# Dividing the first attention's exponentials by their sums on ScalarE instead of VectorE

## The chip, the cores and the metric

The kernel runs on one core of a Trainium2 chip. The metric is the device time of one execution in microseconds (us). The time of a kernel is the median of several runs.

## What is computed

A block of a network over 512 tokens of width 1024, followed by two layers of a second network. Everything is in float32 (products on TensorE are split in high and low parts, three passes each). The change lies in the first block's mixer, in its attention, and in nothing else. Cut to that, the reference is:

```
def chunked_attention(q, k, v, rel_bias):          # 512 tokens in 8 chunks of 64; 8 heads of width 64
    ...
    scores = jnp.einsum('bnqhd,bnkhd->bhnqk', q, kb).astype(jnp.float32) * (ATT_HEAD_DIM ** -0.5)
    ...
    scores = scores + bias[None, :, None, :, :]
    ...
    scores = jnp.where(valid[None, None, :, None, :], scores, jnp.finfo(jnp.float32).min)
    p = jax.nn.softmax(scores, axis=-1).astype(v.dtype)
    out = jnp.einsum('bhnqk,bnkhd->bnqhd', p, vb)
```

A softmax row is computed as exp(s - max) divided by the sum of these exponentials. Because of the causal mask, the row block of query tokens 128i to 128i+127 needs only the first (i + 1) x 128 keys, so a head has four row blocks (i = 0 to 3) of 128, 256, 384 and 512 columns, 1280 columns in all.

## The kernel before

The program is written engine by engine, by hand: each engine has its own list of instructions, which it takes strictly in order, and the lists meet at semaphores. `x.wait_ge(*at("exp", (u, 3)))` waits for an event with that name, and `.then_inc(*up("exp", (u, 3)))` raises it. No scheduler moves anything. A head is called u, from 0 to 7. Heads alternate between two halves of every buffer and between PSUM banks 0 to 2 and 3 to 5.

What happens to one head, in the order of its data:

- VectorE (DVE in the profile) copies the head's queries into `qm` (`one_head`, L1390), and TensorE makes the scores from it (`scores`, L2041), the four row blocks in the order 2, 0, 1, 3.
- VectorE adds scale and bias, writes the row to `pr`, and takes the negated row maximum (`biased_max`, L1404, L1408, L1412).
- ScalarE (ACT) replaces each row block by its exponentials and leaves their sums in `small` (`exps`, L839).
- VectorE waits for the last of the four, makes the reciprocals of the four sums in one instruction (L1418) and multiplies each row block by its reciprocal in place (`normalise`, L1421).
- TensorE transposes the ten 128 x 128 blocks into PSUM (`turn`, L2054), ScalarE copies them to `pt` (`keep_transposed`, L848, four copies), and TensorE multiplies them with the values (`weigh`, L2066). VectorE keeps the product in a high and a low part (`keep`, L1429 and L1430).

The three lists run two heads ahead of each other. After a start with heads 0 and 1, TensorE does `turn(u)`, `weigh(u - 1)`, `scores(u + 2)` in round u; ScalarE does `load_bias(u + 2)` (a DMA issued from ScalarE's queue, L833), `keep_transposed(u)`, `exps(u + 2)`; VectorE does `one_head(u + 2)`, `keep(u - 1)`, `biased_max(u + 2)`, `normalise(u + 2)`.

Before TensorE writes a PSUM bank, `claim` makes it wait for the event of that bank's last reader. For the first matmul of `scores(u + 2)` that reader is `keep_transposed(u)`:

```
TURN_ORDER = (1, 3, 0, 2)
if j != 3:
    claim([b], ("pt", (u, 3 if j == 1 else j)))
```

So `turn(u)` leaves bank 1 (or 4) marked with the event ("pt", (u, 3)), which is the second of the four copies of `keep_transposed(u)`, and `scores(u + 2)`, which begins in that bank, waits for it.

Of the kernel before, what the change touches and what calls it, by code (L numbers as in the profile page):

```python
# [22 lines left out]
ACT = mybir.ActivationFunctionType  # L23
ALU = mybir.AluOpType
AX = mybir.AxisListType

P = 128
# [132 lines left out]
class Counts:  # L160
# [8 lines left out]
    def sem(self, kind):  # L169
        if kind not in self.sems:  # L170
            self.sems[kind] = self.ctx.enter_context(self.nc.semaphore("sm_" + kind))
            self.count[kind] = 0
        return self.sems[kind]

    def up(self, kind, key=None, by=1):
        s = self.sem(kind)
        self.count[kind] += by
        if key is not None:
            self.name(kind, key, kind, self.count[kind])
        return s, by  # L180
# [11 lines left out]
    def at(self, kind, key, plus=0):  # L192
        if self.known is None:
            return self.sem(kind), 1
        sem_kind, v = self.known[(kind, key)]
        out = v + plus
        assert not isinstance(out, int) or out > 0, (kind, key, plus)
        return self.sem(sem_kind), out
# [126 lines left out]
def program(nc, ctx, io, C, first, n_panels, stop):  # L325
    sem, up, at, known = C.sem, C.up, C.at, C.known

    def sb(name, shape, dt=F32, stack=ctx):
        return stack.enter_context(nc.sbuf_tensor("b_" + name, [P] + shape, dt))
# [14 lines left out]
    small = sb("small", [82])  # L344
# [5 lines left out]
    with arena as s:  # L350
# [34 lines left out]
        with ExitStack() as s2:  # L385
            qf = sb("qf", [4, L], F32, s2)
            kf = sb("kf", [4, L], F32, s2)
            pr = sb("pr", [2, 4, L], F32, s2)
# [226 lines left out]
    def _(act):  # L615
# [160 lines left out]
        def mix1():  # L776
# [53 lines left out]
            def load_bias(h):  # L830
                if h >= 2:
                    act.wait_ge(*at("biased", (h - 2, 3)))
                act.dma_start(bias[:, h % 2, :], io["bias_band"][h]).then_inc(*up(f"bias{h % 2}", h, 16))  # L833

            def exps(u):
                for i in range(4):
                    act.wait_ge(*at("max", (u, i)))
                    s = pr[:, u % 2, i, 0:(i + 1) * P]
                    act.activation(s, s, ACT.Exp, bias=small[:, 32 + 4 * (u % 2) + i:33 + 4 * (u % 2) + i],  # L839
                                   accum_out=small[:, 40 + 4 * (u % 2) + i:41 + 4 * (u % 2) + i]).then_inc(*up("exp", (u, i)))  # L840

            def keep_transposed(u):
                for j in TURN_ORDER:
                    act.wait_ge(*at("tr", (u, j)))
                    if u >= 2:
                        act.wait_ge(*at("pv", u - 2))
                    b, c = head_bank(u, 4 - j)
                    act.activation(pt[:, u % 2, j, j * P:L], ps[:, b, c:c + L - j * P], ACT.Copy).then_inc(*up("pt", (u, j)))  # L848

            load_bias(0)  # L850
            load_bias(1)
            exps(0)
            exps(1)
            for u in range(HEADS):
                if u + 2 < HEADS:
                    load_bias(u + 2)
                keep_transposed(u)
                if u + 2 < HEADS:
                    exps(u + 2)
            act.wait_ge(*at("pv", HEADS - 1))  # L860

            act.dma_start(ctxin[:, :, :], io["ctxT"].rearrange("(k p) t -> p k t", p=P)).then_inc(*up("ctx_loaded", "all", 16))
# [272 lines left out]
        def mix_act(st):  # L1135
            if st == "mix1":
                mix1()
            else:
                mix2(st)
# [14 lines left out]
    def _(dve):  # L1154
        def chain(ins):

            ins.then_inc(*up("chain", ("n", C.count.get("chain", 0))))
            dve.wait_ge(sem("chain"), C.count["chain"])
# [177 lines left out]
        def mix1():  # L1336
# [48 lines left out]
            def one_head(u):  # L1385
                if u >= 2:
                    dve.wait_ge(*at("scores", (u - 2, 3)))
                dve.wait_ge(*at("q", u // 2))
                o = 64 * (u % 2)
                dve.tensor_copy(qm[o:o + 64, u % 2, :], qf[o:o + 64, u // 2, :]).then_inc(*up("qm", u))  # L1390

            def biased_max(u):

                dve.wait_ge(*at(f"bias{u % 2}", u))

                chain(dve.memset(bias[0:64, u % 2, 192:256], float(np.finfo(np.float32).min)))
                for i in range(4):
                    dve.wait_ge(*at("scores", (u, i)))
                    if u >= 2:
                        dve.wait_ge(*at("tr", (u - 2, TURN_ORDER[-1])))  # L1400
                    near = max(0, i - 1) * P
                    end = (i + 1) * P
                    b, c = head_bank(u, i + 1)
                    ins = dve.scalar_tensor_tensor(pr[:, u % 2, i, near:end], ps[:, b, c + near:c + end], SCALE,  # L1404
                                                   bias[:, u % 2, 2 * P - (end - near):2 * P], ALU.mult, ALU.add)
                    if near:
                        chain(ins)
                        ins = dve.tensor_scalar(pr[:, u % 2, i, 0:near], ps[:, b, c:c + near], SCALE, pcol("rb_far", u),  # L1408
                                                ALU.mult, ALU.add)
                    ins.then_inc(*up("biased", (u, i)))  # L1410
                    dve.wait_ge(*at("biased", (u, i)))
                    dve.tensor_reduce(small[:, 32 + 4 * (u % 2) + i:33 + 4 * (u % 2) + i], pr[:, u % 2, i, 0:end],  # L1412
                                      AX.X, ALU.max, negate=True).then_inc(*up("max", (u, i)))

            def normalise(u):
                s = slice(40 + 4 * (u % 2), 44 + 4 * (u % 2))
                dve.wait_ge(*at("exp", (u, 3)))
                chain(dve.reciprocal(small[:, s], small[:, s]))  # L1418
                for i in range(4):
                    a = pr[:, u % 2, i, 0:(i + 1) * P]  # L1420
                    dve.tensor_scalar(a, a, small[:, s.start + i:s.start + i + 1], None, ALU.mult).then_inc(*up("probs", (u, i)))  # L1421

            def keep(u):

                o, t = 64 * (u % 2), u // 2
                dve.wait_ge(*at("pv", u))
                src = ps[o:o + 64, 6 + u % 2, :].rearrange("p (a n) -> p a n", a=2)
                hi, lo = hhi[o:o + 64, 2 * t:2 * t + 2, L:TT], hlo[o:o + 64, 2 * t:2 * t + 2, L:TT]
                chain(dve.tensor_copy(hi, src))  # L1429
                dve.tensor_tensor(lo, src, hi.bitcast(F32), ALU.subtract).then_inc(*up("att", u))  # L1430

            for u in range(2):
                one_head(u)
                biased_max(u)
            normalise(0)
            normalise(1)
            for u in range(HEADS):
                if u + 2 < HEADS:
                    one_head(u + 2)
                if u >= 1:  # L1440
                    keep(u - 1)
                if u + 2 < HEADS:
                    biased_max(u + 2)
                    normalise(u + 2)
            keep(HEADS - 1)
            for k in range(KD):
                dve.wait_ge(*at("bhi", ("rec", k)))
# [258 lines left out]
        def mix_dve(st):  # L1706
            if st == "mix1":
                mix1()
            else:
                mix2(st)  # L1710
# [760 lines left out]
```

## Time and profile before

| | |
|---|---|
| median of 3 runs | 4164.0 us (4158.54 to 4168.63) |
| the profiled execution's own time | 4159.26 us |
| its span in the profile | 4157.2 us |
| TensorE busy | 3920.0 us (94%) |
| VectorE busy | 2233.9 us (54%) |
| ScalarE busy | 1336.8 us (32%) |
| GpSimd busy | 1392.8 us (34%) |
| the attention of the change, in the profile | about 624 to 701 us |

All positions are microseconds from the start of the span. A row of the timeline gives start, duration, engine, line, operation and operands; "x4" means that four instructions of one line are merged in it, and in brackets stands how long the engine had been idle and which instruction ended that.

### The profile page before, as it was taken

The page shows a single profiled execution, that of the slowest core. Times are in us where ns is not written, and L with a number is a line of the kernel's source. Part 1 is how long each engine was busy: PE and PEld are TensorE (multiplying, and loading weights), DVE is VectorE, ACT ScalarE, POOL GpSimd, SP SyncE. Part 2 cuts the span into 40 slices and gives each one's busy share as a digit, 9 for nine tenths or more (in the row PEclk, how much of TensorE's full clock was granted, in tenths as well). Part 3 has the DMA queues.
Part 4 walks back from the last instruction along what each step waited for, and adds up shares of the span by engine and source line. Part 5 has one row for each costly group of instructions (what it writes and reads, how often), then busy time and mean ns, then how long its engine had stood idle before and what let it go on. Part 6 is the DMA issues. An engine that isn't in the chain of part 4 may idle for free.

```text
span 4157.2 us, 51144 instructions
## 1 busy us (share of the span) xinstructions
PE 3920.0 (94%) x18864; PEld 3156.5 (76%) x18864; DVE 2233.9 (54%) x3413; ACT 1336.8 (32%) x1774; POOL 1392.8 (34%) x1012
## 2 busy tenths in 40 slices
PE   7999897999998989999999899999898999999999
PEld 6888785877886848857888778888685857777887
DVE  4666746136776371356732357777735357724334
ACT  3222644242224152252232431111324253334223
POOL 2444341435553202203333223322130404553443
PEclk9999999999999999999999999999999999999999
DMA  5455221224442101101222123323110202222222
GB/s 195 175 182 182 81 87 46 91 72 151 151 151 81 68 1 51 46 1 41 71 71 71 51 92 121 111 107 115 61 68 11 86 1 71 93 100 81 91 101 81
DMA packets 57220, 364.69 MB, mean 88 GB/s; under 512 B 5744, under 2 KB 12144, under 8 KB 13936
## 3 DMA queue, kind: packets, MB, share of 16 engines
q1 hardware_dynamic: 42064, 271.11, 18.5%
q10 hardware_dynamic: 15008, 91.49, 5.8%
q8 instruction: 106, 1.74, 0.2%
q14 instruction: 42, 0.34, 0.0%
HBM read 360.49 MB, written 2.10 MB: 87 GB/s over the span
## 4 chain that ended last, share of the span: by engine, by line
issue 61%; POOL 23%; PE 16%; POOLq 0%; DVE 0%; ACT 0%; DVEq 0%; ACTq 0%
POOL b_wlo L585 23%; PE ps L1731 5%; PE ps L1733 5%; PE ps L1732 5%; PE ps L1754 0%; POOLq L599 0%; DVE b_y L1227 0%; POOLq L601 0%; DVE b_x L1231 0%; DVE b_y L1282 0%; PE ps L1816 0%; ACT b_whi L626 0%; PE ps L1803 0%; ACT b_xout L692 0%; DVE b_small L1229 0%
## 5 line engine op out<-in xcount | busy, mean ns | idle before, releaser
L585 POOL TENSOR_TENSOR b_wlo<-b_raw,b_whi 128x512 fp32r<-128x512 f32 x1008 | 1392.6, 1414 | 2743.8 <-ACT b_whi L626 2743.8
L1731 PE MATMUL ps<-b_hhi,b_whi 128*128 128x512 f32 x3032 | 1121.2, 370 | 16.0 <-POOL b_wlo L585 6.2
L1732 PE MATMUL ps<-b_hlo,b_whi 128*128 128x512 f32 x3032 | 1109.5, 366 | 0.0
L1733 PE MATMUL ps<-b_hhi,b_wlo 128*128 128x512 f32 x3032 | 1109.4, 366 | 0.0
L626 ACT ACTIVATE b_whi<-b_raw 128x2048 fp32r<-128x2048 f32 x252 | 481.2, 1910 | 941.5 <-PE ps L1733 915.8
L1731 PEld LDWEIGHTS ps<-b_hhi,b_whi 128*128 128x128 f32 x3032 | 573.8, 189 | 115.4 <-issue 14.6
L1732 PEld LDWEIGHTS ps<-b_hlo,b_whi 128*128 128x128 f32 x3032 | 574.2, 189 | 92.8 <-issue 1.9
L1733 PEld LDWEIGHTS ps<-b_hhi,b_wlo 128*128 128x128 f32 x3032 | 573.5, 189 | 93.7
L1175 DVE SCALAR_TENSOR_TENSOR b_macc<-b_mraw,b_csil,b_macc 128x256 f32<-128x256 f32 x868 | 500.9, 633 | 7.0
L1282 DVE TENSOR_TENSOR b_y<-ps,b_y 128x512 f32<-128x512 f32 x496 | 334.5, 688 | 251.9 <-PE ps L1733 251.9
L1731 PE MATMUL ps<-b_whi,b_dhi 128*128 128x512 f32 x992 | 398.2, 401 | 18.5 <-DVE b_y L1282 13.2
L1733 PE MATMUL ps<-b_whi,b_dlo 128*128 128x512 f32 x992 | 394.5, 398 | 0.0
L1732 PE MATMUL ps<-b_wlo,b_dhi 128*128 128x512 f32 x992 | 394.1, 397 | 0.0
L1531 DVE TENSOR_REDUCE b_small<-ps 128x1 f32<-128x768 f32 (+1 forms) x160 | 135.1, 849 | 221.2 <-PE ps L2194 209.6
L1731 PEld LDWEIGHTS ps<-b_whi,b_dhi 128*128 128x128 f32 x992 | 187.7, 189 | 73.2 <-DVE b_y L1282 24.2
L1642 DVE SCALAR_TENSOR_TENSOR b_cvs<-b_vp,b_par,b_cvs 128x768 f32<-128x768 f32 (+1 forms) x180 | 225.3, 1252 | 5.3
L1733 PEld LDWEIGHTS ps<-b_whi,b_dlo 128*128 128x128 f32 x992 | 187.6, 189 | 45.9
L1732 PEld LDWEIGHTS ps<-b_wlo,b_dhi 128*128 128x128 f32 x992 | 187.9, 189 | 43.4
L932 ACT ACTIVATE b_pr<-ps,b_small 128x768 f32<-128x768 f32 (+1 forms) x160 | 130.0, 813 | 58.7 <-DVE b_small L1531 58.6
L724 ACT ACTIVATE b_dhi<-b_tmp 128x512 fp32r<-128x512 f32 (+1 forms) x108 | 75.1, 696 | 216.8 <-DVE b_tmp L1268 146.3
L1271 DVE TENSOR_TENSOR b_dlo<-b_tmp,b_dhi 128x512 fp32r<-128x512 f32 (+1 forms) x108 | 100.5, 930 | 82.3 <-ACT b_dhi L724 82.3
L1505 DVE TENSOR_TENSOR b_gate<-ps,b_gate 128x768 f32<-128x768 f32 (+1 forms) x48 | 39.4, 821 | 194.1 <-PE ps L1733 194.1
(302 smaller groups left out, 4729.9 us busy)
## 6 DMA issues: line engine op xcount, KB each, us to landing
b_raw<-panels SPq DMA_DIRECT2D x252, 1024.0 KB, 4.8
b_mraw<-mod_panels ACTq DMA_DIRECT2D x78, 1024.0 KB, 4.9
b_y<-mod_panels ACTq DMA_DIRECT2D x3, 1024.0 KB, 15.8
b_xin<-xT SPq DMA_DIRECT2D x1, 2048.0 KB, 25.5
b_mraw<-mod_panels SPq DMA_DIRECT2D x2, 1024.0 KB, 19.0
b_rope<-rope ACTq DMA_DIRECT2D x4, 512.0 KB, 3.6
outT<-b_xout SPq DMA_DIRECT2D x4, 512.0 KB, 3.6
b_mod<-mod_panels ACTq DMA_DIRECT2D x1, 1024.0 KB, 21.1
```

Of the source, the lines that this page charges most:

```text
L585: ins = pool.tensor_tensor(wlo[:, s, c], raw[:, s, c], whi[:, s, c].bitcast(F32), ALU.subtract)
L626: act.activation(whi[:, p % 2, :], raw[:, p % 2, :], ACT.Copy).then_inc(hi_ready, 1)
L724: act.activation(dhi[:, c % 2, n, 0:T], tmp[:, n, 0:T], ACT.Copy).then_inc(*up("hid_hi"))
L932: act.activation(pr2[:, r % 2, rows.slot(j), 0:k1 - k0], s, ACT.Exp, bias=small[:, c:c + 1], accum_out=small[:, c + 4:c + 5]).then_inc(*up ...
L1175: ins = dve.scalar_tensor_tensor(acc, w, s, acc, ALU.mult, ALU.add)
L1271: dve.tensor_tensor(dlo[:, c % 2, n, 0:T], tmp[:, n, 0:T], dhi[:, c % 2, n, 0:T].bitcast(F32), ALU.subtract).then_inc(*up("hid_lo"))
L1282: dve.tensor_tensor(dst, ps[:, 4 + o % 3, :], dst, ALU.add).then_inc(*up("added"))
L1531: dve.tensor_reduce(small[:, c:c + 1], s, AX.X, ALU.max, negate=True).then_inc(*up("nmax", X(rows.tag, r, j)))
L1642: ins = dve.scalar_tensor_tensor(dst, src, f, dst, ALU.mult, ALU.add)
L1731: pe.matmul(out, a[0], b[0], start=first, stop=False)
L1732: pe.matmul(out, a[0], b[1], start=False, stop=False)
L1733: return pe.matmul(out, a[1], b[0], start=False, stop=last)
```

## The change

The four multiplications of a head by its reciprocals leave VectorE's list and enter ScalarE's, as activations of the function Copy whose scale is the column of reciprocals. VectorE keeps only the reciprocal instruction, now in `reciprocals(u)`, which raises a new event, "shares". ScalarE's `normalise(u)` stands behind `exps(u)` in its list and waits for that event once. "probs", which `turn` waits for, is now raised by ScalarE.

```
 act:
+            def normalise(u):
+                act.wait_ge(*at("shares", u))
+                for i in range(4):
+                    a = pr[:, u % 2, i, 0:(i + 1) * P]
+                    act.activation(a, a, ACT.Copy, scale=small[:, 40 + 4 * (u % 2) + i:41 + 4 * (u % 2) + i])\
+                       .then_inc(*up("probs", (u, i)))
             load_bias(0)
             load_bias(1)
-            exps(0)
-            exps(1)
+            for u in range(2):
+                exps(u)
+                normalise(u)
             for u in range(HEADS):
                 if u + 2 < HEADS:
                     load_bias(u + 2)
                 keep_transposed(u)
                 if u + 2 < HEADS:
                     exps(u + 2)
+                    normalise(u + 2)
 dve:
-            def normalise(u):
+            def reciprocals(u):
                 s = slice(40 + 4 * (u % 2), 44 + 4 * (u % 2))
                 dve.wait_ge(*at("exp", (u, 3)))
-                chain(dve.reciprocal(small[:, s], small[:, s]))
-                for i in range(4):
-                    a = pr[:, u % 2, i, 0:(i + 1) * P]
-                    dve.tensor_scalar(a, a, small[:, s.start + i:s.start + i + 1], None, ALU.mult).then_inc(*up("probs", (u, i)))
+                dve.reciprocal(small[:, s], small[:, s]).then_inc(*up("shares", u))
```

(`normalise(u)` is called `reciprocals(u)` in VectorE's list at its three places, behind `biased_max(1)` for heads 0 and 1 and behind `biased_max(u + 2)` in the loop.)

On ScalarE, at the start of the attention, the exponentials of head 0 (the first two rows are the last two of them), those of head 1, and the first work of the loop stand like this in the difference (+ is new; the columns are line, operation, written<-read and shape):

```order
 L839 ACTIVATE b_pr,b_small<-b_pr,b_small 128x384
 L839 ACTIVATE b_pr,b_small<-b_pr,b_small 128x512
+L854 ACTIVATE b_pr<-b_pr,b_small 128x128
+L854 ACTIVATE b_pr<-b_pr,b_small 128x256
+L854 ACTIVATE b_pr<-b_pr,b_small 128x384
+L854 ACTIVATE b_pr<-b_pr,b_small 128x512
 L839 ACTIVATE b_pr,b_small<-b_pr,b_small 128x128
 L839 ACTIVATE b_pr,b_small<-b_pr,b_small 128x256
 L839 ACTIVATE b_pr,b_small<-b_pr,b_small 128x384
 L839 ACTIVATE b_pr,b_small<-b_pr,b_small 128x512
```

The multiplications of head 0 stand ahead of the exponentials of head 1, and those of head 1 follow behind these in the same way. In the loop, the piece for each head reads as follows; L833 is the load of a bias and L848 the first copy of the transposed blocks of the head before:

```order
 L839 ACTIVATE b_pr,b_small<-b_pr,b_small 128x384
 L839 ACTIVATE b_pr,b_small<-b_pr,b_small 128x512
+L854 ACTIVATE b_pr<-b_pr,b_small 128x128
+L854 ACTIVATE b_pr<-b_pr,b_small 128x256
+L854 ACTIVATE b_pr<-b_pr,b_small 128x384
+L854 ACTIVATE b_pr<-b_pr,b_small 128x512
 L833 DMA b_bias<-bias_band 128x256
 L848 ACTIVATE b_pt<-ps 128x384
```

The bias load and the copies of the transposed blocks stand behind four more activations. On VectorE, around the end of a head in the loop, this stood before (L1412 is the last row maximum, L1390 the next head's query copy, L1429 the first part of `keep`):

```order
L1412 TENSOR_REDUCE b_small<-b_pr 128x1
L1418 RECIPROCAL b_small<-b_small 128x4
L1421 TENSOR_SCALAR b_pr<-b_pr,b_small 128x128
L1421 TENSOR_SCALAR b_pr<-b_pr,b_small 128x256
L1421 TENSOR_SCALAR b_pr<-b_pr,b_small 128x384
L1421 TENSOR_SCALAR b_pr<-b_pr,b_small 128x512
L1390 COPY b_qm<-b_qf 64x512
L1429 CAST b_hhi<-ps 64x2x256
```

and this stands there now (the same instructions have other line numbers in the changed file):

```order
L1421 TENSOR_REDUCE b_small<-b_pr 128x1
L1427 RECIPROCAL b_small<-b_small 128x4
L1399 COPY b_qm<-b_qf 64x512
L1435 CAST b_hhi<-ps 64x2x256
L1436 TENSOR_TENSOR b_hlo<-ps,b_hhi 64x2x256
```

Four instructions per head are gone from VectorE, and the rest follows directly. TensorE's list is the same.

## Rows read from the trace of the kernel before

**Rows 1.** Busy time by engine, 640 to 690 us (columns in its first row).
```profile
core 0: us, PE busy (x) PEld busy (x) DVE busy (x) ACT busy (x) POOL busy (x), PEclk, DMA share, GB/s
640.00:690.00 50.00, 38.76 (x147) 26.11 (x147) 39.66 (x104) 21.64 (x66) 0.00 (x0) 0.84 0.05 14
```

**Rows 2.** Timeline of VectorE, head 4, from its first score row on.
```profile
661.70 0.29 DVE L1404 SCALAR_TENSOR_TENSOR b_pr<-ps,b_bias 128x128 f32<-128x128 f32 x1
...
665.29 0.69 DVE L1412 TENSOR_REDUCE b_small<-b_pr 128x1 f32<-128x512 f32 x1
666.86 0.18 DVE L1418 RECIPROCAL b_small<-b_small 128x4 f32<-128x4 f32 x1 [0.88 <-ACT b_pr L839]
667.07 1.28 DVE L1421 TENSOR_SCALAR b_pr<-b_pr,b_small 128x128 f32<-128x128 f32 x4
```

**Rows 3.** Timeline of ScalarE at the end of head 4's exponentials.
```profile
666.01 0.72 ACT L839 ACTIVATE b_pr<-b_pr,b_small 128x512 f32<-128x512 f32 x1 [0.86 <-DVE b_small L1412]
666.02 0.33 ACTq L833 DMA_DIRECT2D b_bias<-bias_band  x1
666.64 0.19 ACT L839 ACTIVATION_READ_ACCUMULATOR b_pr<-b_pr,b_small 128x1 f32 x1
666.73 1.40 ACT L848 ACTIVATE b_pt<-ps 128x384 f32<-128x384 f32 x4
```

**Rows 4.** Timeline of TensorE: scores (L2041), products (L2066), transposes (L2054), next stage (L1731).
```profile
642.00 4.05 PE L2041 MATMUL ps<-b_kf,b_qm 128*128 128x384 f32 x8
...
651.44 3.81 PE L2041 MATMUL ps<-b_kf,b_qm 128*128 128x384 f32 x8 [2.14 <-DVE b_qm L1390]
...
660.09 2.42 PE L2041 MATMUL ps<-b_kf,b_qm 128*128 128x384 f32 x8 [1.29 <-DVE b_qm L1390]
...
663.44 2.32 PE L2066 MATMUL ps<-b_pt,b_x 128*128 128x512 f32 x8
...
686.62 4.01 PE L2041 MATMUL ps<-b_kf,b_qm 128*128 128x384 f32 x8 [3.09 <-DVE b_qm L1390]
...
695.76 1.31 PE L2054 MATMUL ps<-b_cst,b_pr 128*128 128x128 f32 x10 [1.88 <-DVE b_pr L1421]
...
701.14 0.48 PE L1731 MATMUL ps<-b_hhi,b_whi 128*128 128x512 f32 x1
```

**Rows 5.** Groups of ScalarE's instructions by shape: busy us, mean ns | idle before.
```profile
L839 ACT ACTIVATE b_pr<-b_pr,b_small 128x512 f32<-128x512 f32 x8 | 5.8, 721 | 6.9 <-DVE b_small L1412 6.9
L839 ACT ACTIVATE b_pr<-b_pr,b_small 128x384 f32<-128x384 f32 x8 | 4.9, 616 | 5.6 <-DVE b_small L1412 5.6
L839 ACT ACTIVATE b_pr<-b_pr,b_small 128x256 f32<-128x256 f32 x8 | 4.1, 508 | 3.6 <-DVE b_small L1412 3.6
L839 ACT ACTIVATE b_pr<-b_pr,b_small 128x128 f32<-128x128 f32 x8 | 3.2, 402 | 20.3 <-DVE b_small L1412 20.3
L848 ACT ACTIVATE b_pt<-ps 128x384 f32<-128x384 f32 x8 | 3.8, 474 | 2.7 <-PE ps L2054 2.7
L848 ACT ACTIVATE b_pt<-ps 128x128 f32<-128x128 f32 x8 | 2.1, 267 | 0.0
L919 ACT ACTIVATE b_gate<-ps 128x512 f32<-128x512 f32 x24 | 14.4, 599 | 96.8 <-PE ps L1733 96.8
L805 ACT ACTIVATE b_gx<-ps,b_par 128x512 f32<-128x512 f32 x8 | 5.5, 692 | 0.0
```

**Rows 6.** Timeline of VectorE: end of head 1, head 2, end of head 7.
```profile
638.27 0.17 DVE L1418 RECIPROCAL b_small<-b_small 128x4 f32<-128x4 f32 x1
...
644.00 0.29 DVE L1404 SCALAR_TENSOR_TENSOR b_pr<-ps,b_bias 128x128 f32<-128x128 f32 x1 [2.46 <-PE ps L2041]
...
647.87 0.69 DVE L1412 TENSOR_REDUCE b_small<-b_pr 128x1 f32<-128x512 f32 x1
...
692.65 0.69 DVE L1412 TENSOR_REDUCE b_small<-b_pr 128x1 f32<-128x512 f32 x1
```

**Rows 7.** Busy time and granted clock while head 7's scores run.
```profile
686.50:689.80 3.30, 3.19 (x7) 2.27 (x8) 2.30 (x7) 0.37 (x2) 0.00 (x0) 0.50 0.00 0
```

**Rows 8.** DMA issues, 620 to 702 us: size and median us to landing.
```profile
b_bias<-bias_band ACTq DMA_DIRECT2D x8, 128.0 KB, 2.0
```

More of the change, by code:

```diff
@@ L1434, in mix1 @@
                 biased_max(u)
-            normalise(0)
-            normalise(1)
+            reciprocals(0)
+            reciprocals(1)
             for u in range(HEADS):
@@ L1443, in mix1 @@
                     biased_max(u + 2)
-                    normalise(u + 2)
+                    reciprocals(u + 2)
             keep(HEADS - 1)
```

## Prediction

> **What bounds the kernel now.** I read the page first: TensorE is busy nearly throughout, and the attention of the change is one of the few stretches in which it waits. Then the busy time of 640 to 690 us: TensorE works 38.8 of 50 us there, VectorE 39.7, ScalarE 21.6, and no GpSimd work or large transfer is under way [rows 1]. Then the timelines of the three engines, which show why nobody is full. Take head 4. Its last row maximum ends at 665.29 + 0.69 = 665.98; from here on I call that moment t. ScalarE starts the last exponential 0.03 us later and has its sum at 666.83 [rows 3]. VectorE, idle for 0.88 us, makes the reciprocals until t + 1.06 and then multiplies for 1.28 us [rows 2]; only then come the query copy and the next scores, which wait for that copy [rows 4]. So VectorE's list, with its one wait on ScalarE, sets the pace. ScalarE fills its own gap with the four copies of the head before (1.40 us from t + 0.75) [rows 3], which are long done when TensorE wants their banks. From t of head 2 (648.56) to t of head 7 (693.34) are five rounds, 44.78 us, or 8.96 each [rows 6].
>
> TensorE's clock matters too. The eight records of a head's scores take 2.42 us for head 4 but about 4 us for heads 2, 3 and 7 [rows 4], and in the last of these the granted clock is 0.50, that is 1.2 GHz, not 2.4 [rows 7]. Scores that follow a pause of 2.14 or 3.09 us were slow; those after 1.29 us were not, nor were the transposes after 1.88 [rows 4].
>
> After the attention, TensorE goes on at once (701.14) [rows 4] with work that only it limits, so I carry a shift of that start to the end one to one.
>
> **The change, part by part.**
>
> *Removed:* 1.28 us of VectorE per head [rows 2]. That is worth 8 x 1.28 = 10 us if nothing else comes to wait.
>
> *Added on ScalarE:* four activations per head, 1280 columns, in place in SBUF, with a scale read from a column. No such row exists. From below: the four copies of L848 are the same 1280 columns without a column operand, 1.40 us in a row [rows 3]. From above: the four exponentials have a column operand (the bias), 721, 616, 508 and 402 ns [rows 5]. In a row each starts about 0.10 us before the end of the one ahead (666.64 against 666.01 + 0.72) [rows 3], so four take 2.25 - 0.3 = 1.94 us. That a column operand itself costs is to be seen on two sigmoids out of PSUM: 599 ns without, 692 ns with one [rows 5]. I take 1.94, since the new instruction shares operand kind and memory with the exponentials.
> The Trainium skill, page "ScalarE: Activation LUTs", section "What ACT_TABLE_LOAD costs", gives 186 ns + 0.833 ns per column, about 93 ns more for each column operand, and 93 ns of overlap. By it the four would take 1.90 us, an estimate; the sum below would change by 0.3 us. The same page's section "Rules for kernel authors" speaks against the change: it sends a multiplication to VectorE. The trace agrees, as VectorE does the four in 1.28 us.
>
> *What now waits.* Behind `normalise(u + 1)` on ScalarE stand the bias load and `keep_transposed(u)`; and `scores(u + 2)` claims a bank that the second of these copies frees. Until now this was free of charge: the copies ran while VectorE waited and multiplied. Now they come last, and the round becomes a loop through all three engines. From t:
> - last exponential, sum and reciprocals: 1.06 [rows 2]
> - event to ScalarE 0.04, the four multiplications 1.94
> - to the end of the second copy: 0.47 - 0.10 + 0.27, less 0.07 for its overlapped start: 0.57 [rows 5]
> - to TensorE: 0.05; so scores start at t + 3.66, and the query copy, which now follows the reciprocals directly, no longer matters
> - start of scores to VectorE's first score row: 2.0 at half clock (642.00 to 644.00) [rows 4, 6]. At full clock the trace bounds it: below 1.61 (660.09 to 661.70, where VectorE did not wait), and above 1.0, the share of 512 of 1280 columns in 2.42 us [rows 2, 4]. I take 1.2.
> - from there to the next t: 644.00 to 648.56, 4.56, at half clock; 661.70 to 665.98, 4.28, at full [rows 2, 6]
>
> Together 10.22 at half clock and 9.14 at full, against 8.96 now. Which? Behind the scores TensorE has 3.25 us of transposes and products (head 4's scores end at 662.51, what follows them at 665.76 [rows 4]). At half clock, with 4.0 of scores, it is idle from t + 3.66 + 4.0 + 3.25 = t + 10.9 until the next scores at t + 13.9: 3.0 us. At full clock, with 2.42, it is idle from t + 9.3 to t + 12.8: 3.5. Both pauses are above 2.14, so I take half clock for all five rounds: 5 x 10.22 = 51.1, that is **+6.3 us**.
>
> *The start.* `normalise(0)` stands ahead of `exps(1)` and waits for reciprocals that VectorE makes only behind head 1's last maximum, at 638.44 [rows 6]. Then, one after another: 0.04 + 1.94 (to 640.42); head 1's four exponentials, which used to be nearly done by then, with sums: 2.25 + 4 x 0.19 - 0.4 = 2.6 (642.95, starting 0.07 early); reciprocals 0.20 (643.15); 1.98 (645.13); 0.57 to the second copy of head 0 (645.7); scores of head 2 at 645.75 instead of 642.00 [rows 4]: **+3.8 us**.
>
> *The end.* Head 7's transposes start at t + 3.09 (1.06 + 0.04 + 1.94 + 0.05) instead of at 695.76 = t + 2.42 [rows 4, 6]. What follows keeps its length: **+0.7 us**.
>
> *Costed at nothing.* The bias load, issued 0.01 us after the last exponential started [rows 3], is now issued as the last multiplication starts, t + 2.3 or so, and lands 2.0 later [rows 8], t + 4.3. VectorE wants it before the first score row, at t + 5.7 (4.9 at full clock). The scores cover it. If ScalarE issued it only at the end of the multiplications it would be t + 5.0, and cost 0.2 per round at full clock only. VectorE's wait for the product of the head before is equally covered.
>
> Sum: 6.3 + 3.8 + 0.7 = 10.8 us. The profiled execution would go from 4159.3 (span 4157.2 and 2.1 around it) to 4170.1. It lies 4.7 us below the median of the runs, 4164.0; on that, **4174.8 us**.
>
> **Rivals.**
> A. *The clock stays at full.* For it: pauses of 3 us may not always bring the fall, and with 9.14 per round the loop adds 0.9 over five. Against it: every pause of 2.14 or more did. Price: 0.9 + 3.8 + 0.7 = +5.4, 4169.4.
> B. *The multiplication is as cheap as a plain copy* (1.40). It stands once in each of five rounds, twice in the start and once in the end, so 8 x 0.54 = 4.3 comes off: +6.5, or +1.1 with A; 4165 to 4170.5. Against it: the two sigmoids.
> C. *Faster: ScalarE's slack takes the work.* If the scores did not wait for the copies of ScalarE, VectorE's round would lose its 1.28 us, and five rounds with half of start and end would give about -8 us, 4156. The point from which it decides: the path from reciprocals to first score row must stay under 8.96 - 1.06 - 4.4 = 3.5 us. My terms give 4.6, or 3.8 at full clock; with B and A together 3.3, which saves 1 us in all and loses it to the start. The Trainium skill speaks for this rival: "Perfetto Trace Analysis", section "Identifying the Most-Contended Engine", says to relieve the engine with the highest occupancy, and of the two engines between which the work moves that is VectorE, 39.7 us to 21.6.
> D. *Dearer.* TensorE's clock remains down through the transposes and products too, so that one more engine is late, or ScalarE's queue issues its load late: +12 to +18, about 4179.
>
> **How the numbers follow.** A measurement of this kernel can tell about 0.2%, 8.3 us, from no change. Forecast (+8 to +13) 0.61, A (most rounds at full clock, +5 to +8) 0.17, B 0.10, C 0.04, D 0.08. Slower by over 0.2%: nearly all of the forecast and D, 0.68; faster: 0.03; within: 0.29. The range takes in A, most of B and the low part of D: 4165 to 4181. The forecast's own range is 4172 to 4178.
>
> **What would show it.** Each activation of L854 at 0.40 to 0.72 us by shape; each `scores` released by ScalarE's copy (L848), not by the query copy; VectorE idle for 2 us or more before its first score row, released by TensorE; scores of 4 us in nearly all heads; rounds of about 10.2 us; the scores of head 2 near 645.8 us and the next stage near 712 us. I would be wrong if the scores were still released by the query copy, if L854 took under 0.3 us at 128 columns, or if the granted clock stayed at 1.0.

## The result, and the profile after

| | before | changed |
|---|---|---|
| median of 20 runs | 4160.39 us | 4172.44 us |
| lowest and highest | 4153.45, 4170.9 | 4163.57, 4181.55 |
| profiled execution: span | 4157.2 us | 4171.4 us |
| VectorE busy | 2233.9 us | 2223.2 us |
| ScalarE busy | 1336.8 us | 1351.2 us |

The changed kernel is slower: the ratio of its time to that of the kernel before is 1.0025, with a 95% interval of 1.0017 to 1.0033. That is 10.4 us (7.1 to 13.7) of 4160; the prediction said 10.8. The two medians of the table lie 12.05 us apart. The predicted time, 4174.8 us, stood on a median of three runs before, 4164.0; over 20 runs that median is 4160.39. VectorE lost 10.7 us of work and ScalarE gained 14.4, and in this kernel the gain of VectorE bought nothing.

The first thing to read is again the stretch of the attention. Its rows answer to [rows 1]: the columns are length, busy time of TensorE, its weight loads, VectorE, ScalarE and GpSimd, then the granted clock.

```profile
640.00:690.00 50.00, 32.65 (x116) 21.75 (x117) 26.36 (x66) 30.62 (x84) 0.00 (x0) 0.79 0.04 14
```

VectorE falls from 39.7 to 26.4 of 50 us, ScalarE rises from 21.6 to 30.6, and TensorE, whose work has not changed, falls from 38.8 to 32.7: TensorE and VectorE both wait longer. The next fence, TensorE's timeline, answers to [rows 4].

```profile
627.05 2.32 PE L2047 MATMUL ps<-b_kf,b_qm 128*128 128x384 f32 x8
...
647.97 4.21 PE L2047 MATMUL ps<-b_kf,b_qm 128*128 128x384 f32 x8 [2.57 <-ACT b_pt L848]
...
658.35 4.08 PE L2047 MATMUL ps<-b_kf,b_qm 128*128 128x384 f32 x8 [2.92 <-ACT b_pt L848]
...
668.61 4.08 PE L2047 MATMUL ps<-b_kf,b_qm 128*128 128x384 f32 x8 [2.93 <-ACT b_pt L848]
...
678.89 4.08 PE L2047 MATMUL ps<-b_kf,b_qm 128*128 128x384 f32 x8 [2.95 <-ACT b_pt L848]
...
709.34 2.10 PE L2060 MATMUL ps<-b_cst,b_pr 128*128 128x128 f32 x10 [2.50 <-ACT b_pr L854]
711.24 5.40 PE L2072 MATMUL ps<-b_pt,b_x 128*128 128x512 f32 x16
716.40 0.48 PE L1737 MATMUL ps<-b_hhi,b_whi 128*128 128x512 f32 x1
```

Look at the brackets: the scores (now L2047) used to be released by VectorE's query copy, L1390; now ScalarE's copy of transposed blocks, L848, releases all of heads 2 to 7, and all six take 4 us or more. One round of ScalarE and VectorE shows why, from head 4's last maximum, at 674.51 + 0.69 = 675.20 (answers to [rows 2, 3]):

```profile
675.23 0.72 ACT L839 ACTIVATE b_pr<-b_pr,b_small 128x512 f32<-128x512 f32 x1 [0.86 <-DVE b_small L1421]
...
676.29 0.40 ACT L854 ACTIVATE b_pr<-b_pr,b_small 128x128 f32<-128x128 f32 x1 [0.25 <-DVE b_small L1427]
676.30 0.33 ACTq L833 DMA_DIRECT2D b_bias<-bias_band  x1
676.60 1.61 ACT L854 ACTIVATE b_pr<-b_pr,b_small 128x256 f32<-128x256 f32 x3
678.12 1.39 ACT L848 ACTIVATE b_pt<-ps 128x384 f32<-128x384 f32 x4
```

```profile
674.51 0.69 DVE L1421 TENSOR_REDUCE b_small<-b_pr 128x1 f32<-128x512 f32 x1
676.08 0.18 DVE L1427 RECIPROCAL b_small<-b_small 128x4 f32<-128x4 f32 x1 [0.88 <-ACT b_pr L839]
...
678.42 0.11 DVE L1405 MEMSET b_bias<- 64x64 f32 x1 [0.28 <-DMA b_bias<-bias_band]
680.96 0.29 DVE L1413 SCALAR_TENSOR_TENSOR b_pr<-ps,b_bias 128x128 f32<-128x128 f32 x1 [2.43 <-issue]
```

The reciprocals are ready at t + 1.06 as before. ScalarE multiplies from t + 1.09 to t + 3.01, its copies follow, TensorE starts the next scores at 678.89 = t + 3.69, and VectorE, idle for 2.43 us, begins at t + 5.76. (The profile can't name a releaser for that idle time and writes "issue"; it ends 2.07 us after TensorE has started the scores.) The ends of the five rounds can be read from the reciprocals, which always start 0.88 us after t:

```profile
655.54 0.18 DVE L1427 RECIPROCAL b_small<-b_small 128x4 f32<-128x4 f32 x1 [0.88 <-ACT b_pr L839]
...
707.15 0.18 DVE L1427 RECIPROCAL b_small<-b_small 128x4 f32<-128x4 f32 x1 [0.88 <-ACT b_pr L839]
```

707.15 - 655.54 = 51.61 us for five rounds, 10.32 each, against 44.78 and 8.96 [rows 6].

I use three measures from here on: **attention**, from head 0's scores to the first matmul of the next stage; **rounds**, the five from head 2 to head 7; and **end**, from head 7's t to the next stage. Before, the attention was 701.14 - 624.51 = 76.63 us (head 0's scores started at 624.51); changed it is 716.40 - 627.05 = 89.35 us. The difference, 12.72 us, is 3.56 in the start, 6.83 in the rounds and 2.33 in the end. The start as measured here runs to head 2's last maximum and so takes in that head's scores. The remaining 1.5 us between the two spans lie outside the attention.

### The profile page after: what moved, and what is told of

Read it like the earlier page. It is cut to its first block, busy times and chain, and to the rows that moved or that the text cites. A ratio compares the mean times of both kernels' runs of the same rounds, so it can differ in the third digit from the quotient of the medians.

```text
span 4171.4 us, 51144 instructions
## 1 busy us (share of the span) xinstructions
PE 3929.1 (94%) x18864; PEld 3164.8 (76%) x18864; DVE 2223.2 (53%) x3381; ACT 1351.2 (32%) x1806; POOL 1392.6 (33%) x1012
## 4 chain that ended last, share of the span: by engine, by line
issue 61%; POOL 23%; PE 16%; POOLq 0%; DVE 0%; ACT 0%; DVEq 0%; ACTq 0%
POOL b_wlo L585 23%; PE ps L1737 5%; PE ps L1739 5%; PE ps L1738 5%; PE ps L1760 0%; POOLq L599 0%; DVE b_y L1236 0%; POOLq L601 0%; DVE b_x L1240 0%; DVE b_y L1291 0%; PE ps L1822 0%; ACT b_whi L626 0%; PE ps L1809 0%; ACT b_xout L692 0%; DVE b_small L1238 0%
## 5 line engine op out<-in xcount | busy, mean ns | idle before, releaser
L1737 PEld LDWEIGHTS ps<-b_hhi,b_whi 128*128 128x128 f32 x3032 | 574.3, 189 | 114.5 <-issue 13.7
```

The lines of the kernel that those rows point to most:

```text
L1737: pe.matmul(out, a[0], b[0], start=first, stop=False)
```

## The experiments

**Theory.** What costs is the place in ScalarE's list. The multiplications stand ahead of the copies that free the banks, so the scores wait for ScalarE; the waits open pauses in TensorE's work, and its clock falls in them. **Rivals.** The multiplication is simply dearer on ScalarE, and it lies on the way to the transposes, so the order doesn't matter; or the clock is a bystander.

The results side by side, attention, rounds and end each from one profiled execution, the ratio from timed executions beside the kernel before (the last three profiles of the table have no such ratio):

| kernel | attention | rounds | end | ratio (95% interval) |
|---|---|---|---|---|
| before | 76.63 | 44.78 | 7.80 | |
| changed | 89.35 | 51.61 | 10.13 | 1.0025 (1.0017 to 1.0033) |
| reciprocals of head 0 early | 85.21 | 50.69 | 10.14 | 1.0008 (0.9997 to 1.0019) |
| copies first | 75.06 | 38.13 | 11.76 | 0.9990 (0.9980 to 1.0000) |
| both | 71.53 | 37.94 | 11.99 | 0.9987 (0.9977 to 0.9996) |
| scale 1.0 | 83.48 | 48.35 | 8.12 | 1.0016 (1.0007 to 1.0025) |
| changed, pauses filled | 81.55 | 45.81 | 8.49 | 1.0007 (0.9998 to 1.0016) |
| before, ScalarE busier | 80.26 | 48.23 | 8.13 | 1.0004 (0.9994 to 1.0013) |
| both, head 7 apart | 69.13 | 37.96 | 9.95 | 0.9985 (0.9976 to 0.9993) |
| the same, pause filled | 68.15 | 37.92 | 8.49 | 0.9978 (0.9968 to 0.9987) |
| before, pauses filled | 74.37 | 43.19 | 7.81 | |
| before again | 75.79 | 44.70 | 7.81 | |
| changed again | 85.18 | 48.93 | 8.49 | |

### The start alone

```
-            for u in range(2):
-                one_head(u)
-                biased_max(u)
-            reciprocals(0)
+            one_head(0)
+            biased_max(0)
+            one_head(1)
+            reciprocals(0)
+            biased_max(1)
             reciprocals(1)
```

> The changed kernel with the start alone mended: VectorE makes head 0's reciprocals before head 1's maxima, so ScalarE's multiplications of head 0 fall into an idle time ahead of head 1's exponentials. Theory (the order of the lists costs the time, through the copies that free TensorE's banks): the scores of head 2 start about 3.5 us sooner than in the changed kernel, counted from head 0's scores (17.4 us instead of 20.9), the five rounds stay at 10.3 us, the attention takes 86 us instead of 89.4, and the ratio to the kernel before is 1.0017. Rival (each multiplication is simply dearer on ScalarE, 8 x 0.66 us, wherever it stands): nothing moves, 89.4 us, 1.0025.

Measured: the attention is 85.2 us, and the scores of head 2 start 17.7 us after head 0's, as the next rows (TensorE) show.

```profile
627.03 2.32 PE L2048 MATMUL ps<-b_kf,b_qm 128*128 128x384 f32 x8
...
644.72 4.02 PE L2048 MATMUL ps<-b_kf,b_qm 128*128 128x384 f32 x8 [5.20 <-ACT b_pt L848]
```

The start cost is gone (17.5 before, 20.9 changed), and the rounds are nearly untouched (one head's scores ran at full clock after a pause of 1.72 us). The evidence is that distance of 17.7 us and not the attention as a whole: the changed kernel's second profile, further below, also has an attention of 85.2 us, with 21.1 us to head 2's scores. As expected by the theory: 3.2 us of the loss were nothing but ScalarE standing idle until VectorE came to head 0's reciprocals. The ratio's interval, 0.9997 to 1.0019, fits the expectation of 1.0017; it excludes neither the time before nor, as it overlaps with 1.0017 to 1.0033, the changed kernel's.

### The copies ahead of the multiplications

ScalarE's list for head u, from head 1 on (the loop is written anew for it; only this exchange is shown, and the load of the bias keeps its place behind the multiplications of the head before):

```
             exps(u)
+            keep_transposed(u - 1)
             normalise(u)
-            keep_transposed(u - 1)
```

> The changed kernel with one exchange in ScalarE's list: the copies of the transposed blocks of head u - 1 stand ahead of head u's multiplications, behind its exponentials. The same instructions otherwise. Theory: the scores wait for the query copy again, not for ScalarE; a round is VectorE's own, 7.4 us at TensorE's full clock and 8.1 at half clock, instead of 10.3 (changed) and 8.96 (before). The end pays 1.7 us for the multiplications of head 7 behind the copies of head 6, and the start is 1.6 us longer than before. Attention 72 to 76 us (before 76.6, changed 89.4), ratio 0.999 to 1.000. Rival (dearer multiplications as such): still about 5 us above the kernel before, 82 us or more, ratio 1.0012 or more.

### Both

> Both orders mended: head 0's reciprocals early, and the copies ahead of the multiplications. Theory: the gains add, the scores of head 2 start 15.4 us after head 0's (before 17.5, changed 20.9), rounds of 7.4 to 8.1 us, attention 69 to 72 us, ratio 0.998 to 0.999, so the same division of work that made the kernel slower makes it faster. Rival (dearer multiplications): above 1.0012.

Measured for the first: 75.06 us, rounds of 7.63; for both together: 71.53 us, rounds of 7.59. The instructions are the same as in the changed kernel, and the five rounds fell from 51.6 to 38 us. VectorE's reciprocals of heads 2 and 7 show it for the first of the two kernels:

```profile
653.16 0.18 DVE L1426 RECIPROCAL b_small<-b_small 128x4 f32<-128x4 f32 x1 [0.88 <-ACT b_pr L839]
...
691.29 0.18 DVE L1426 RECIPROCAL b_small<-b_small 128x4 f32<-128x4 f32 x1 [0.88 <-ACT b_pr L839]
```

With both, ScalarE's timeline behind head 3's last maximum (656.77) reads

```profile
656.80 0.72 ACT L839 ACTIVATE b_pr<-b_pr,b_small 128x512 f32<-128x512 f32 x1 [0.86 <-DVE b_small L1420]
...
657.52 0.47 ACT L848 ACTIVATE b_pt<-ps 128x384 f32<-128x384 f32 x1
...
657.89 1.02 ACT L848 ACTIVATE b_pt<-ps 128x128 f32<-128x128 f32 x3
658.79 1.92 ACT L854 ACTIVATE b_pr<-b_pr,b_small 128x128 f32<-128x128 f32 x4
```

and TensorE's scores, of which the next are head 4's and head 5's,

```profile
658.30 2.40 PE L2047 MATMUL ps<-b_kf,b_qm 128*128 128x384 f32 x8 [1.70 <-ACT b_pt L848]
...
665.84 2.42 PE L2047 MATMUL ps<-b_kf,b_qm 128*128 128x384 f32 x8 [1.61 <-DVE b_qm L1398]
```

start at t + 1.5, run at full clock, and are released now by the one engine, now by the other: the two arrive together. The multiplications take the same 1.92 us, longer than VectorE's 1.28, but they no longer hold up the scores. So the rival of the dearer multiplication falls for the rounds, and so does any reading by which this work must not go to ScalarE.

What both versions lose is the end: 11.76 and 11.99 us against 7.80. Head 7's transposes wait for multiplications that stand behind head 6's copies, TensorE pauses for 4.11 us, and what follows runs at half clock in part. I had expected 1.7 us more than before for it; it was 4.

### The price of the column

```
-                    act.activation(a, a, ACT.Copy, scale=small[:, 40 + ...])
+                    act.activation(a, a, ACT.Copy, scale=1.0)
```

> The changed kernel with the multiplications on ScalarE made by the constant 1.0 in place of the column of reciprocals; the division is left out, all waits stay. Theory: each of the four loses the price of its column operand, about 0.09 us, so a head's four take 1.55 us instead of 1.92, and since they stand once in every round, twice in the start and once in the end, the attention is 8 x 0.37 = 3 us shorter, 86.4 us, ratio 1.0017. If the multiplications were not on the path that sets the time, the attention stays at 89.4 us.

This kernel leaves out the division. Measured: 83.48 us, 5.9 less than the changed kernel, not 3. The four activations take 1.55 us, as expected (ScalarE, head 4):

```profile
679.13 0.31 ACT L854 ACTIVATE b_pr<-b_pr 128x128 f32<-128x128 f32 x1 [0.24 <-DVE b_small L1427]
...
679.35 1.33 ACT L854 ACTIVATE b_pr<-b_pr 128x256 f32<-128x256 f32 x3
```

In every round the scores start at t + 3.32 or 3.33, where the changed kernel has 3.68 or 3.69: that is the price of the columns, 0.37 us, whole, so the multiplications are on the path. The rest is the clock: one head's scores ran at full clock after a pause of 1.99 us, and the end came through at 8.12 us, after a pause of 1.64 us in place of 2.50. That this second saving comes from the shorter path is not shown: the unchanged kernel in its second profile, 85.18 us, saved nearly as much by the clock alone. The ratio, 1.0016 (1.0007 to 1.0025), is close to the expected 1.0017, but its interval overlaps with the changed kernel's.

### TensorE's pauses filled

```
+            def fill(u, n):
+                if u >= 2:
+                    pe.wait_ge(*at("att", u - 2))
+                for _ in range(n):
+                    pe.matmul(ps[:, 6 + u % 2, :], const("ident"), kf[:, 0, :], start=True, stop=True)
             ...
                 turn(u)
                 if u >= 1:
                     weigh(u - 1)
+                if 1 <= u < HEADS - 1:
+                    fill(u, 3)
                 if u + 2 < HEADS:
                     scores(u + 2)
```

> The changed kernel with three matmuls of 512 columns added in each of TensorE's pauses ahead of the scores of heads 3 to 7 and ahead of head 7's transposes; nobody reads their result, they fill a pause of about 3 us with 2.6 to 2.9 us of work. Theory (half of the loss is TensorE's clock, which falls because the new loop leaves pauses of 3 us): the granted clock stays at 1.0, scores take 2.4 us instead of 4.1, a round 9.2 us instead of 10.3, the end 8.4 us instead of 10.1, attention about 82 us instead of 89.4, ratio 1.0008. Rival (the clock is a bystander, the loop waits for ScalarE alone): rounds stay near 10.3 us, or grow with the added work, 89 us or more.

The same edit in the kernel before:

> The kernel before with the same three unread matmuls in each of TensorE's pauses from head 3 on. Theory: at full clock its round is VectorE's own 8.64 us, so five rounds take 43.2 us instead of 44.8 and the attention 75.0 us instead of 76.6; the clock cost the kernel before only 1.6 us, against 7.8 us in the changed one. Rival (the clock takes as much from both): about 69 us.

Measured: 81.55 us for the changed kernel with filling and 74.37 us for the kernel before with filling. The first fence shows the granted clock (the seventh number, 1.00) in the rounds of the filled changed kernel, the second one of its rounds.

```profile
659.00:701.00 42.00, 38.20 (x153) 23.02 (x154) 28.33 (x70) 25.78 (x72) 0.00 (x0) 1.00 0.04 13
```

```profile
673.69 2.74 PE L2081 MATMUL ps<-b_kf,b_cst 128*128 128x512 f32 x6
677.37 2.40 PE L2047 MATMUL ps<-b_kf,b_qm 128*128 128x384 f32 x8 [0.94 <-ACT b_pt L848]
```

A round takes 9.16 us (45.81 / 5), where the prediction's sum for full clock said 9.14. In the kernel before with filling it takes 8.64 (43.19 / 5), and the granted clock of its rounds is 1.00 too:

```profile
655.00:698.00 43.00, 41.34 (x162) 24.23 (x161) 36.65 (x96) 19.62 (x60) 0.00 (x0) 1.00 0.05 16
```

Both filled, the two kernels lie 81.55 - 74.37 = 7.2 us apart; that is what the order of the list costs with the clock up in the rounds. Of the first profiles' 12.7 us the other 5.5 come from the clock, which takes 89.35 - 81.55 = 7.8 us from the changed kernel and 76.63 - 74.37 = 2.3 us from the kernel before. Against the second profiles of both kernels, further below, the clock's amounts are only 3.6 and 1.4 us. The clock rival falls, and the theory holds with both halves: the order makes the wait, and the clock falls in many of the longer pauses.

### ScalarE busier in the kernel before

Its multiplications remain on VectorE; behind the exponentials of heads 2 to 7 stand four activations whose result nobody reads.

```
+            def extra_work(u):
+                if u >= 3:
+                    act.wait_ge(*at("extra", u - 1))
+                for j in range(1, 5):
+                    dst = pt[:, 0, j, 0:j * P] if j < 4 else scratch[:, :]
+                    ins = act.activation(dst, qf[:, 0, 0:j * P], ACT.Copy, scale=eps[:, :])
+                ins.then_inc(*up("extra", u))
             ...
                     exps(u + 2)
+                    extra_work(u + 2)
```

> The kernel before, its multiplications on VectorE as they were, with four activations of the same shapes and operand kinds (a Copy scaled by a column, 1.92 us together) added on ScalarE behind the exponentials of heads 2 to 7. Nobody reads their result, so they add no step to the way from exponentials to transposes; they only stand ahead of the copies that free TensorE's banks. Theory (the place in ScalarE's list is what costs): scores start at t + 3.35 instead of t + 2.8, wait for ScalarE's copy, at half clock mostly; rounds of 9.9 us instead of 8.96, the end 0.9 us longer, attention 82 us instead of 76.6, ratio 1.0013. Rival (what costs is the multiplication on the way to the transposes): ScalarE was idle for half the time, the extra work disappears in it, 76.6 us, 1.000.

Measured: 80.26 us, 3.6 more than before, with rounds of 9.65. The sign of it is the release by ScalarE's copy, here with the last maximum of the head before, from VectorE, ahead of it:

```profile
681.89 0.69 DVE L1422 TENSOR_REDUCE b_small<-b_pr 128x1 f32<-128x512 f32 x1
```

```profile
685.91 3.98 PE L2051 MATMUL ps<-b_kf,b_qm 128*128 128x384 f32 x8 [2.90 <-ACT b_pt L849]
```

From t (682.58) to the scores these are 3.33 us, and so in all five rounds, where the kernel before has 2.75 to 2.88. Two microseconds of work on an engine that is idle more than half the time cost two thirds of a microsecond per round, without touching the data's way. The size fell short of the expected 82: head 4's scores ran at full clock after a pause of 2.03 us, and the end grew by 0.3 us instead of 0.9. The ratio of the runs, 1.0004, doesn't tell it from no change; only the trace does.

### Head 7 apart, and the last pause filled

In the kernel with both orders, for head 7 only `normalise(7)` stands ahead of `keep_transposed(6)`. The second of the two kernels also has `fill(6, 3)` ahead of `turn(7)`.

> As both orders mended, but for head 7 alone the multiplications stand ahead of the copies of head 6, since no scores follow that would wait for them. Theory: head 7's transposes start at t + 3.1 instead of t + 4.1, the end takes about 10.1 us instead of 12.0, attention 69.7 us instead of 71.5, ratio 0.998. Rival (the end is set by TensorE's clock, not by this order): 71.5 us.

> The kernel of the run above with three matmuls that nobody reads in TensorE's pause ahead of head 7's transposes. Theory: transposes and products of the end run at full clock, 1.26 and 4.5 us, the end takes 8.4 us, attention 68 us, ratio 0.998: the fastest version. Rival: the added matmuls delay the transposes and give it back, 69.7 us.

Measured: 69.13 and 68.15 us, ends of 9.95 and 8.49, as expected within 0.6 us. The end of the second:

```profile
684.17 2.74 PE L2084 MATMUL ps<-b_kf,b_cst 128*128 128x512 f32 x6
687.56 1.31 PE L2063 MATMUL ps<-b_cst,b_pr 128*128 128x128 f32 x10 [0.65 <-ACT b_pr L854]
688.71 4.52 PE L2075 MATMUL ps<-b_pt,b_x 128*128 128x512 f32 x16
```

This version is faster than both kernels: 0.9978 of the time before (0.9968 to 0.9987), with the division on ScalarE. How much of it the filling gives, 0.9985 against 0.9978, the runs can't tell, since the intervals overlap; in the traces the end is 1.5 us shorter and the attention 1.0 us.

### Both kernels once more

> The kernel before once more, unchanged, for the spread of a profile: attention 76.6 us if the pattern of the clock repeats, 75 to 78 us if it does not; the wait for the scores by the query copy in every head.

> The changed kernel once more, unchanged, for the spread of a profile: attention 88 to 90 us if the clock falls in nearly every pause again (each head that escapes takes 1.1 us off), the scores of heads 2 to 7 released by ScalarE's copy.

Measured: 75.79 and 85.18 us. The kernel before repeats. The changed one is 4.2 us shorter than in its first profile, outside of what I expected. Its waits are the same, as the scores of heads 3 to 7 again start at t + 3.68 or 3.69; its clock is not. These rows of TensorE are heads 6 and 7 of the repetition:

```profile
689.18 2.40 PE L2047 MATMUL ps<-b_kf,b_qm 128*128 128x384 f32 x8 [2.16 <-ACT b_pt L848]
...
698.34 4.61 PE L2047 MATMUL ps<-b_kf,b_qm 128*128 128x384 f32 x8 [3.51 <-ACT b_pt L848]
...
708.10 1.31 PE L2060 MATMUL ps<-b_cst,b_pr 128*128 128x128 f32 x10 [1.07 <-ACT b_pr L854]
```

Between full and half there are also cases in between. Head 4's scores in that profile take 4.08 us, but their first block is ready sooner: VectorE begins 1.61 us after TensorE (1.81 for head 3, 1.25 for head 5), against 2.07 in the first profile:

```profile
669.83 4.08 PE L2047 MATMUL ps<-b_kf,b_qm 128*128 128x384 f32 x8 [2.71 <-ACT b_pt L848]
```

```profile
671.44 0.29 DVE L1413 SCALAR_TENSOR_TENSOR b_pr<-ps,b_bias 128x128 f32<-128x128 f32 x1 [1.95 <-issue]
```

So the attention costs 9 to 13 us more than before, by which pauses happen to bring the clock down. The mean of the two differences, 11.1 us, lies by the 10.4 of the timed runs.

## Why the prediction came true, and where its steps were off

The direction, the size (10.8 predicted, 10.4 measured) and the mechanism held. That the size agrees to 0.4 us is partly luck: the attention of the two pairs of profiles differs by 12.7 and by 9.4 us, and the prediction had no rule that tells which. By its steps:

- *The wait that replaces the removed work*: right. The scores of heads 2 to 7 are released by L848, those of heads 3 to 7 at t + 3.69 (predicted 3.66), and exchanging the order alone took 13.5 us off the five rounds (51.6 to 38.1), which shows it.
- *The price of four multiplications*: 1.94 predicted, 1.92 measured. The shapes, which no trace of before had:

```profile
L854 ACT ACTIVATE b_pr<-b_pr,b_small 128x512 f32<-128x512 f32 x8 | 5.6, 706 | 0.0
L854 ACT ACTIVATE b_pr<-b_pr,b_small 128x384 f32<-128x384 f32 x8 | 4.8, 599 | 0.0
L854 ACT ACTIVATE b_pr<-b_pr,b_small 128x256 f32<-128x256 f32 x8 | 3.9, 492 | 0.0
L854 ACT ACTIVATE b_pr<-b_pr,b_small 128x128 f32<-128x128 f32 x8 | 3.2, 402 | 8.0 <-DVE b_small L1427 8.0
```

  The bound from the exponentials, with their column of biases, was the right one to take; the plain copies were 0.5 us too low. The Trainium skill's "ScalarE: Activation LUTs", section "What ACT_TABLE_LOAD costs", made it 1.90, an estimate, with about 93 ns for each column operand; here 1.92 - 1.55 = 0.37 us for four agree with it.
- *The start*: 3.8 predicted for the scores of head 2, 3.43 measured (20.92 - 17.49 from head 0's scores), and 3.45 in the second pair of profiles. The four exponentials of head 1, which now run without waits, take less than I had taken from rows in which each waited for its maximum: the whole chain from the first multiplication of head 0 to the end of head 1's reciprocals was 4.31 us, not 4.67.
- *The rounds*: +6.3 predicted, +6.8 in the first profile and +4.2 in the second. The length of a round at either clock was right within 0.1 (10.32 for 10.22; 9.16 for 9.14, in the filled kernel). What was wrong is the rule for which clock applies, and that a head has either one or the other. From the pauses of one profile I had read that those of 2.14 us or more bring the fall. In the second profile of the kernel before, scores after a pause of 2.70 us took 2.43 us, and in the second of the changed one those after 2.16 took 2.40:

```profile
654.42 2.43 PE L2041 MATMUL ps<-b_kf,b_qm 128*128 128x384 f32 x8 [2.70 <-DVE b_qm L1390]
```

  The length of a pause alone doesn't decide. In that execution of the changed kernel rival A came true for one head of five, and in part for the three before it; their four rounds took 10.04, 9.86, 9.50 and 9.15 us.
- *The end*: +0.7 predicted, +2.33 in the first profile, +0.69 in the second (8.49 less 7.80 or 7.81). The sum had it right for full clock and missed that the pause of 2.5 us ahead of the last transposes can bring the clock down too. This was the term mis-sized most in the first profile. The errors don't cancel there: that profile is 1.9 us above the sum, and the second pair 1.4 us below it.
- *The bias load at nothing*: the cost was right, the time was not. It is issued 0.01 us after the first multiplication starts (t + 1.1), not with the last (t + 2.3). VectorE waits 0.28 us for it, and then 2.43 us more for the scores, which cover it, as said.
- *Rivals*: B (as cheap as a copy) is out by 1.92 us. C (faster) was right about the slack and failed on its condition: with the copies out of the way it came true for the rounds, 38 us, as "both" shows, though the ratio of 0.9987, 5.4 us, stayed short of its 8 us, as the end grew by 4.2. The rule by which it was argued, of "Perfetto Trace Analysis" in the Trainium skill, section "Identifying the Most-Contended Engine", points at the engine that really paces the round, and relieving it pays only once no other engine's list holds the scores up.

## What to carry to other kernels

Work given to an idle engine isn't free by its idleness: ask what stands behind the new instructions in that engine's list, and who waits for that. Here the same four instructions cost 0.25% in one place and, with their neighbours moved, end in a kernel 0.13% faster (0.15% with head 7 apart, 0.22% with one pause filled as well). And where a stage waits on an engine whose clock follows its activity, cost each new pause at both clock levels, in every place where it appears, the last one too.

## What the runs showed of the hardware

- Whether a pause brings TensorE's clock down is not fixed by its length. Pauses of 1.1 to 2.0 us left it up in the traces read here; of those from 2.1 to 2.8 us, some did and some did not; those of 2.9 us and more were followed by slow scores, except for 2.90, 2.96 and 3.14 us ahead of head 2 in the three kernels with both orders, where the scores took 2.40 us.
- The same kernel's attention can so differ by 4.2 us between two executions (89.35 and 85.18) though the scores of heads 3 to 7 start at t + 3.68 or 3.69 in both.
- ScalarE's queue issues a DMA well before the activations ahead of it have run: behind four activations in the list, the bias load left 0.01 us after the first of them started (676.30 against 676.29, and so in all six rounds of that profile).
